# Seven products of a group as two PSUM chains and one bank, with ScalarE copies between them

### What is the reference?

```python
h = rmsnorm(x, norm_w[l])
proj = jnp.einsum('bsd,de->bse', h, w_in[l])            # 4096 -> 18432
u_p, z_p, u_c, b_c, c_c, z_c, g_logit = jnp.split(proj, SPLIT_POINTS, axis=-1)
y_pool = causal_multiscale_pool(u_p, pool_w[l], pool_scale[l]) * jax.nn.silu(z_p)
y_conv = causal_gated_shortconv(u_c, b_c, c_c, conv_w[l], conv_b[l]) * jax.nn.silu(z_c)
br = jnp.einsum('bsnc,ncd->bsnd', jnp.stack([y_pool, y_conv], axis=2), w_branch[l])
gates = jax.nn.sigmoid(g_logit.reshape(b, s, N_BRANCHES, d) + gate_b[l])
merged = jnp.sum(gates * br, axis=2)
x = x + jnp.einsum('bsd,de->bse', merged, w_out[l])
return rmsnorm(x, final_norm_w)
```

### Which lines change?

The order of the products becomes M3, M1, M4, M2, M5, M6, M7. M3, M2 and M6 run on in one bank ("U"), M4, M5 and M7 in another ("W"), and M1 has a bank of its own ("R"). After M3, M4, M2 and M5 ScalarE copies the running value out, and M1 too: five copies in place of three, and the next product of a chain starts once the copy of the last is made. VectorE makes the results in five operations in place of six, of which three read only SBUF. So that every part of the chain has the right sign, the sums of weights and of tokens for M3, M4, M6 and M7 are made with the opposite sign. The halo gets bank 5 and the pooling's mix banks 5 and 7. The functions of ScalarE, the operations of VectorE and the loads of the weight blocks are put in a new order, and the scratch space of the software DMA is set to 8192.

```diff
+ORDER = [M3, M1, M4, M2, M5, M6, M7]
+AT = {_m: _i for _i, _m in enumerate(ORDER)}
+CHAIN = {M3: "U", M2: "U", M6: "U", M4: "W", M5: "W", M7: "W", M1: "R"}
+BANKS = ({"U": 0, "R": 2, "W": 1}, {"U": 3, "R": 4, "W": 6})
+HALO_BANK, MIX_BANK = 5, 7
...
-RAW = {"22": 0, "21": 1, "12": 2, "11": 3}
-RAW_ORDER = ("22", "21", "12", "11")
+RAW = {"22": 0, "12": 1, "11": 2, "21": 3}
+RAW_ORDER = ("22", "12", "11", "21")
...
-    nc = bass.Bass("TRN2", target_bir_lowering=False)
+    nc = bass.Bass("TRN2", target_bir_lowering=False, dynamic_dma_scratch_size=8192)
...
-        S3 = [SV[:, 0 * TH:1 * TH], SV[:, 3 * TH:4 * TH]]
-        S1 = [SV[:, 1 * TH:2 * TH], SV[:, 4 * TH:5 * TH]]
-        S4 = [SV[:, 2 * TH:3 * TH], SV[:, 5 * TH:6 * TH]]
+        S3 = SV[:, 6 * TH:7 * TH]
+        S1 = [SV[:, 0 * TH:1 * TH], SV[:, 3 * TH:4 * TH]]
+        S4 = [SV[:, 1 * TH:2 * TH], SV[:, 4 * TH:5 * TH]]
+        S2 = [SV[:, 2 * TH:3 * TH], SV[:, 5 * TH:6 * TH]]
+        S5 = [SV[:, 7 * TH:8 * TH], SV[:, 8 * TH:9 * TH]]
...
                 t.wait_ge(t3_made, g + 1)
-                bank_free(g, "A")
-                product(g, M3, "A", True, ("21", 0, True, pe_h21) if halo else None)
+                bank_free(g, "U")
+                product(g, M3, True, ("21", 0, True, pe_h21) if halo else None)
                 t.wait_ge(t1_made, g + 1)
-                bank_free(g, "C")
-                product(g, M1, "C", True, ("11", 0, False, None) if halo else None)
+                bank_free(g, "R")
+                product(g, M1, True, ("11", 0, False, None) if halo else None)
+                t.wait_ge(t4_made, g + 1)
+                bank_free(g, "W")
+                product(g, M4, True, ("12", 1, True, pe_h12) if halo else None)
+                loaded(g, "11")
+                t.wait_ge(s3_copied, g + 1)
+                product(g, M2, False, ("22", 1, False, pe_halo) if halo else None)
                 loaded(g, "22")
-                bank_free(g, "B")
-                if g >= 1 and has_halo(g - 1):
-                    t.wait_ge(hb_copied, HALOS_BEFORE[g])
-                product(g, M5, "B", True, ("12", 1, True, pe_h12) if halo else None)
+                t.wait_ge(s4_copied, g + 1)
+                product(g, M5, False)
+                t.wait_ge(t6_made, g + 1)
+                t.wait_ge(s2_copied, g + 1)
+                product(g, M6, False)
                 t.wait_ge(t7_made, g + 1)
-                t.wait_ge(s1_copied, g + 1)
-                product(g, M7, "C", False, ("22", 1, False, pe_halo) if halo else None)
-                t.wait_ge(t4_made, g + 1)
-                bank_free(g, "D")
-                product(g, M4, "D", True)
-                t.wait_ge(t6_made, g + 1)
-                t.wait_ge(s3_copied, g + 1)
-                product(g, M6, "A", False)
-                loaded(g, "11")
-                t.wait_ge(s4_copied, g + 1)
-                product(g, M2, "D", True)
+                t.wait_ge(s5_copied, g + 1)
+                product(g, M7, False)
...
             for g in range(NG):
                 i = g % 2
+                before = GROUPS[g - 1][0] if g else None
+                if before in ("zp", "zc", "cc"):
+                    functions(g - 1)
                 copies_free(g)
-                a.wait_ge(pe_prod, NT * g + M3 + 1)
-                a.activation(out=S3[i], in_=bank(g, "A")[:, 0:TH], func=AF.Copy).then_inc(s3_copied, 1)
-                a.wait_ge(pe_prod, NT * g + M1 + 1)
-                a.activation(out=S1[i], in_=bank(g, "C")[:, 0:TH], func=AF.Copy).then_inc(s1_copied, 1)
-                kind, n = GROUPS[g]
-                if g >= 1:
+                if g:
+                    a.wait_ge(y_made, g)
+                a.wait_ge(pe_prod, NT * g + AT[M3] + 1)
+                a.activation(out=S3, in_=bank(g, "U")[:, 0:TH], func=AF.Copy).then_inc(s3_copied, 1)
+                a.wait_ge(pe_prod, NT * g + AT[M1] + 1)
+                a.activation(out=S1[i], in_=bank(g, "R")[:, 0:TH], func=AF.Copy).then_inc(s1_copied, 1)
+                if before in ("wh", "wo"):
                     functions(g - 1)
+                a.wait_ge(pe_prod, NT * g + AT[M4] + 1)
+                a.activation(out=S4[i], in_=bank(g, "W")[:, 0:TH], func=AF.Copy).then_inc(s4_copied, 1)
+                if g:
+                    final_weights(g - 1)
+                a.wait_ge(pe_prod, NT * g + AT[M2] + 1)
+                a.activation(out=S2[i], in_=bank(g, "U")[:, 0:TH], func=AF.Copy).then_inc(s2_copied, 1)
+                a.wait_ge(pe_prod, NT * g + AT[M5] + 1)
+                a.activation(out=S5[i], in_=bank(g, "W")[:, 0:TH], func=AF.Copy).then_inc(s5_copied, 1)
                 if has_halo(g):
-
-                    if kind == "up" and n % 2:
-                        a.wait_ge(pl_fixed, 2 * n)
-                    elif kind == "up" and n:
-                        a.wait_ge(conv_y, 4 * n)
-                    elif kind == "uc" and n % 2 == 0:
-                        a.wait_ge(pl_fixed, 2 * (n + 2))
-                    elif kind == "uc":
-                        a.wait_ge(conv_y, 4 * n)
-                    elif kind == "cc" and n:
-                        a.wait_ge(cv_made, 6 * n)
-                    a.wait_ge(pe_halo, HALOS_BEFORE[g] + 1)
-                    for ch, copied in ((0, ha_copied), (1, hb_copied)):
-                        to = hc[:, ch * HALO:(ch + 1) * HALO] if kind == "cc" else padded(WA, ch)[:, 0:HALO]
-                        a.activation(out=to, in_=halo_bank(g)[:, ch * HALO:(ch + 1) * HALO],
-                                     func=AF.Copy).then_inc(copied, 1)
-                a.wait_ge(pe_prod, NT * g + M4 + 1)
-                a.activation(out=S4[i], in_=bank(g, "D")[:, 0:TH], func=AF.Copy).then_inc(s4_copied, 1)
-                if g >= 1:
-                    final_weights(g - 1)
+                    halo_copies(g)
+                if before in ("gt", "gh"):
+                    functions(g - 1)
             functions(NG - 1)
...
+            def y_sum(g):
+                v.wait_ge(s3_copied, g + 1)
+                v.wait_ge(s4_copied, g + 1)
+                add(S4[g % 2], S4[g % 2], S3).then_inc(y_made, 1)
+
+            def c21(g):
+                area_free(g)
+                v.wait_ge(s2_copied, g + 1)
+                v.wait_ge(y_made, g + 1)
+                sub(dest(g, 1, 0), S2[g % 2], S4[g % 2]).then_inc(c21_made, 1)
+
             def c12(g):
-                area_free(g)
-                v.wait_ge(s3_copied, g + 1)
-                v.wait_ge(pe_prod, NT * g + M5 + 1)
-                add(dest(g, 0, 1), bank(g, "B")[:, 0:TH], S3[g % 2]).then_inc(c12_made, 1)
+                v.wait_ge(s5_copied, g + 1)
+                sub(dest(g, 0, 1), S5[g % 2], S4[g % 2]).then_inc(c12_made, 1)
+
+            def c22(g):
+                v.wait_ge(s1_copied, g + 1)
+                v.wait_ge(pe_prod, NT * g + AT[M6] + 1)
+                v.wait_ge(c12_made, g + 1)
+                sub(dest(g, 1, 1), S1[g % 2], bank(g, "U")[:, 0:TH]).then_inc(c22_made, 1)
 
             def c11(g):
-                v.wait_ge(s4_copied, g + 1)
-                v.tensor_tensor(out=D2, in0=S4[g % 2], in1=bank(g, "B")[:, 0:TH], op=ALU.subtract).then_inc(d2_made, 1)
-                v.wait_ge(pe_prod, NT * g + M7 + 1)
-                v.wait_ge(d2_made, g + 1)
-                add(dest(g, 0, 0), bank(g, "C")[:, 0:TH], D2).then_inc(c11_made, 1)
-
-            def c21_c22(g):
-                v.wait_ge(pe_prod, NT * g + M2 + 1)
-                v.wait_ge(s1_copied, g + 1)
-                v.tensor_tensor(out=S1[g % 2], in0=S1[g % 2], in1=bank(g, "D")[:, 0:TH],
-                                op=ALU.subtract).then_inc(d1_made, 1)
-                add(dest(g, 1, 0), bank(g, "D")[:, 0:TH], S4[g % 2]).then_inc(c21_made, 1)
-                v.wait_ge(d1_made, g + 1)
-                add(dest(g, 1, 1), bank(g, "A")[:, 0:TH], S1[g % 2]).then_inc(c22_made, 1)
+                v.wait_ge(pe_prod, NT * g + AT[M7] + 1)
+                v.wait_ge(c22_made, g + 1)
+                sub(dest(g, 0, 0), S1[g % 2], bank(g, "W")[:, 0:TH]).then_inc(c11_made, 1)
...
             for g in range(NG):
+                last_squares = g and GROUPS[g - 1][0] in ("wh", "wo")
                 if g:
-                    c21_c22(g - 1)
+                    c11(g - 1)
+                    first_use(g - 1)
+                    if not last_squares:
+                        second_use(g - 1)
+                if g + 1 < NG:
+                    sums_first(g + 1)
+                if last_squares:
+                    second_use(g - 1)
+                y_sum(g)
+                if g + 1 < NG:
+                    sum_t4(g + 1)
                 if has_halo(g):
                     sum_t7(g)
-                if g:
-                    first_use(g - 1)
+                    sum_t6(g)
+                c21(g)
+                if g + 1 < NG and not has_halo(g + 1):
+                    sum_t7(g + 1)
+                    sum_t6(g + 1)
                 c12(g)
```

(143 more changed lines are left out.)

39 lines of the change are left out of this document (17 added, 22 removed).

### What did one profiled run look like?

How to read it: one execution, slowest core, us unless ns; L and a number is a source line. 1 busy time by engine, 2 the same in 40 slices (tenths; PEclk the granted TensorE clock), 3 DMA queues, 4 the chain that set the end, 5 groups by cost and what they waited for, 6 DMA issues and landing times.

```text
span 2926.0 us, 40052 instructions; the slowest of 8 cores (2920.2 to 2926.0 us)
## 1 busy us (share of the span) xinstructions
PE 2806.7 (96%) x14492; PEld 1305.9 (45%) x14492; DVE 1744.5 (60%) x2353; ACT 514.9 (18%) x750; POOL 369.1 (13%) x685
## 2 busy tenths in 40 slices
PE   0999999999999999999999999999999999999995
PEld 0444444444444444444444444444444443444444
DVE  7854555545574555645543443334789999866637
ACT  4501111111101111011111111111211111222221
POOL 0001111111110111111111111101111111100031
PEclk9999999999999999999999999999999999999997
DMA  9568779787887879788799999964977779787799
GB/s 267 89 117 141 122 122 136 127 138 128 128 130 139 121 122 140 119 134 122 128 161 163 163 166 161 164 131 149 301 236 222 225 223 300 224 188 176 184 300 318
DMA packets 173469, 499.22 MB, mean 171 GB/s; under 512 B 14944, under 2 KB 75744, under 8 KB 160096
## 3 DMA queue, kind: packets, MB, share of 16 engines
q0 software_dynamic: 85904, 307.28, 61.4%
q1 hardware_dynamic: 87376, 189.40, 19.8%
HBM read 638.57 MB, written 147.46 MB: 269 GB/s over the span
## 4 chain that ended last, share of the span: by engine, by line
PE 91%; DVE 4%; DMA 2%; issue 1%; SPq 1%; ACT 0%; DVEq 0%; ACTq 0%
PE ps L462 86%; PE ps L488 2%; PE ps L574 2%; DMA BIG<-x 1%; PE ps L553 1%; DVE BIG L795 1%; DVE BIG L789 1%; DMA BIG<-gate_hold 1%; SPq L1253 1%; PE ps L457 0%; DVE SV L789 0%; SPq L1286 0%; DVE WR L789 0%; DVE STG L789 0%; DVE WR L792 0%
## 5 line engine op out<-in xcount | busy, mean ns | idle before, releaser
L462 PE MATMUL ps<-BIG,WR 128*128 128x512 bf16 x11984 | 2631.6, 379 | 10.2 <-DVE WR L792 7.7
L462 PEld LDWEIGHTS ps<-BIG,WR 128*128 128x128 bf16 x11984 | 1167.9, 98 | 1428.1 <-issue 18.5
L789 DVE TENSOR_TENSOR WR<-WR 128x2048 bf16<-128x2048 bf16 (+1 forms) x387 | 392.3, 1036 | 39.9 <-PE ps L457 38.0
L789 DVE TENSOR_TENSOR BIG<-ps,SV 128x512 f32<-128x512 f32 x292 | 194.5, 687 | 336.6 <-PE ps L462 324.9
L1410 POOL DMA_DIRECT2D WR<-win x300 | 159.2, 533 | 1695.5 <-PE ps L462 1603.5
L792 DVE TENSOR_TENSOR WR<-WR 128x2048 bf16<-128x2048 bf16 (+1 forms) x258 | 266.7, 1034 | 0.0
L740 ACT ACTIVATE SV<-ps 128x512 f32<-128x512 f32 x129 | 77.0, 597 | 1051.5 <-PE ps L462 1051.5
L457 PE MATMUL ps<-hh,WR 128*128 128x16 bf16 x1536 | 261.4, 170 | 0.0
L879 DVE TENSOR_TENSOR SV<-SV,ps 128x512 f32<-128x512 f32 x129 | 88.5, 686 | 282.4 <-ACT SV L764 282.4
L764 ACT ACTIVATE SV<-ps 128x512 f32<-128x512 f32 x129 | 77.0, 597 | 716.6 <-PE ps L462 716.6
L887 DVE TENSOR_TENSOR SV<-SV,ps 128x512 f32<-128x512 f32 x129 | 88.3, 685 | 171.7 <-PE ps L462 171.7
(11 more groups left out here) (112 smaller groups left out, 965.4 us busy)
## 6 DMA issues: line engine op xcount, KB each, us to landing
WR<-win POOLq DMA_DIRECT2D x300, 512.0 KB, 8.2
wbr_half<-wbr POOLq DMA_DIRECT2D x64, 512.0 KB, 12.8
WR<-wbr_half POOLq DMA_DIRECT2D x128, 256.0 KB, 6.5
BIG<-x SPq DMA_DIRECT2D x27, 1024.0 KB, 14.6
gate_hold<-BIG SPq DMA_DIRECT2D x27, 1024.0 KB, 5.7
WR<-wo POOLq DMA_DIRECT2D x40, 512.0 KB, 10.0
BIG<-gate_hold SPq DMA_DIRECT2D x17, 1024.0 KB, 12.6
ys_hold<-STG SPq DMA_DIRECT2D x16, 896.0 KB, 19.4
```

Source lines behind the costliest of these rows:

```text
L462: ins = t.matmul(bank(g, name)[:, 0:TH], w[:, k * 128:(k + 1) * 128], operand(g, m, k), start=fresh and k == 0, stop=k == K - 1, skip_grou ...
L789: return v.tensor_tensor(out=out, in0=in0, in1=in1, op=ALU.add)
```

### How long did it take before?

| | before |
|---|---|
| median of 3 executions | 2930.96 us (2928.78 to 3456.51) |
| the profiled execution | 2927.53 us, span 2926.0 us on its slowest core |
| spans of the 8 cores | 2920.2 to 2926.0 us |
| TensorE busy | 2806.7 us, 96% of the span |
| VectorE busy | 1744.5 us, 60% |
| ScalarE busy | 514.9 us, 18% |
| GpSimd busy | 369.1 us, 13% |
| the chain that ended last | TensorE 91%, VectorE 4%, DMA 2% |

### Faster or slower?

The edit hardly moved the run time (+0.41%).

The changed kernel takes 2943.25 us (median of 19 executions, lowest 2941.25) beside 2930.99 us for the kernel before on the same chips: a ratio of 1.0041, 95% interval 1.003 to 1.0052, so 12 us slower. In some executions one die or both ran at a lower clock; the ratios leave these out, the medians do not and can stand 1 to 2 us higher for them.

What follows compares the result with a forecast made beforehand. The prediction took TensorE's unchanged matmul time as the bound, with the other engines mostly off the path. Its terms, 2931 + 3 - 4 + 2.5 + 0.5, were given as about 2932 us, range 2920 to 2948.

Steps and rivals of the forecast that it cites:

- the pooling groups: Around the widest window's pooling, M6's weight sum was to come 1.7 us later, and as much at most one pair earlier: 3 us more.
- the branch groups: From 2300 to 2620 us, fewer VectorE operations ahead of the next sums were to win 3 to 5 us of TensorE's idle 7.7.
- the start of the output groups: In two half-size output groups, ScalarE's squares and scalings between awaited copies were to cost 1 to 1.5 us each: 2.5 us more.
- the tail: At the kernel's end, weights asked for up to three products later were to cost 0 to 2 us, entered as 0.5.
- TensorE sets the pace and its work doesn't change: Whole kernel: the main matmul's 2631.6 us over 11984 instructions cannot shrink, as the change keeps their number.
- The danger named as strongest: In 44 half-size groups, three copy links each 0.5 us late would cost 66 us, giving 2997 us; slower end given 0.03.
- the step that failed: In two half-size output groups, ScalarE squares and scales between copies that TensorE waits for: 2.5 us more.
- The 27 us in hand: At the kernel's end, the slack claimed for weights asked for up to three products later, with a cost of 0 to 2 us.

### Why the time came out 11 us above the forecast, inside its range

The forecast added a cost of 3 us in the pooling groups, a gain of 4 us in the branch groups, a cost of 2.5 us at the start of the output groups and 0.5 us in the tail to 2931 us. These terms make 2933 us and not the 2932 that it gave. Measured, they are 3.4, 1.4, 10.1 and 0.5 us, and the kernel takes 2943.25 us where the kernel before takes 2930.99.

- **TensorE sets the pace and its work doesn't change.** Right. A full group takes 24.17 us in both kernels, 112 matmuls at 215.8 ns. The Trainium skill ("TensorE: Matmul & The Clock Gate", section "Back-to-back issue gap") gives 512 / 2.4 + 2.5 ns, about 216 ns, for an isolated matmul of 512 columns and about 131 ns for one in a stream with its weight loads. The stream of this kernel agrees with the first figure and not with the second. So 62 us less on VectorE (89 were reckoned) and 150 us more on ScalarE (154 reckoned) are worth nothing by themselves, and only waits count.
- **Copies between products in half-size groups.** The danger named as strongest, three links per group each 0.5 us late, 66 us in all, did not come: of the 32 half-size groups ahead of the last branch groups every one takes 12.09 us in both kernels, but for one pair of 12.36 and 11.81 us that evens out. A product of 8 matmuls lasts 1.73 us and a copy 0.60 us, and ScalarE had waited 1.13 us for each product's end, so the copy starts at once, and one more product runs before the next one of its chain.
- **Squares of ScalarE between the copies: the step that failed.** The forecast was 2.5 us, for the length of the squares and scalings of ScalarE in two half-size output groups. Measured at the output groups' start: 10.1 us, of which 3.7 us in those two and 6.4 us in the first full group, which the forecast left out. It is the main cause of the measured slowdown. Two things bring it about. Between the end of M1, behind which the squares start, and the product that needs the copy of M4 behind them, four products ran before the change and two run now (13.8 and 6.9 us in a full group). And the change moved VectorE's adding of the squares behind the weight sums of the next group. So a load that lands late, which held up nothing of TensorE's before, now goes through weight sum, adding, square and copy to M5: TensorE waited 5.98 us there on the slowest core and 3.1 to 5.9 us on the others. With the squares and their adding behind the copies for the half-size groups' squares alone, the kernel took 2932.29 us in place of 2943.25. With the adding alone put ahead of the weight sums, the first full group was back at 24.2 us from 30.6, and of the 10.1 us 2.9 stayed: these are the part that the forecast had in mind.
- **The pooling groups.** Right in place and kind, and near in size partly by luck: 3 us forecast, 3.4 us measured (1.0 in the third pooling pair, 2.4 in the fourth). In the fourth pair VectorE's weight sum for M6 was to come 1.7 us later. TensorE's wait for it grew by 0.7 us only, from 2.47 to 3.21. The rest is the clock, which the forecast left out: after the wait it fell to 0.50 on six cores, and in the kernel before on two. With the sums for M6 and M7 ahead of the next group's, the kernel took 2937.32 us, 6 us less, as even the wait of the kernel before went.
- **The branch groups: mis-sized.** 3 to 5 us were to be won, 1.4 us were in the median of the cores, and that is not clear of the cores' spread (88.8 to 96.8 us for this part after the change, 94.3 to 97.2 before). On the slowest cores the step was even lost: 95.6 us before and 96.8 after. VectorE's relief shows at first: the groups br 26, 27 and 28 of the slowest core in the kernel before, 12.4, 11.8 and 13.1 us, became 12.09 each. But in the groups behind VectorE waits for gates that come back from memory, and hands that wait on (start us, length us, engine, line, what; in brackets the idle time before; L824 multiplies by the gates, L821 is a weight sum):

```profile
2452.72 2.50 DVE L824 TENSOR_TENSOR BIG<-BIG,SV 128x512 f32<-128x512 f32 x4 [6.15 <-DMA BIG<-gate_hold]
...
2460.75 0.68 DVE L821 TENSOR_TENSOR WR<-WR 128x1024 bf16<-128x1024 bf16 x1
...
2461.79 3.15 PE L474 MATMUL ps<-BIG,WR 128*128 128x512 bf16 x7 [6.83 <-DVE WR L821]
```

  In the kernel before this load had landed (at 2447.0 us) when VectorE came to it (at 2448.9). Here it lands at 2452.6 us and VectorE comes 2.3 us sooner, so VectorE waits for 6.15 us, and behind it TensorE for 6.83 us. So most of the wait is a later load. Counted from the start of M1's copy in the same group, it lands between 1.6 us ahead and 1.1 us behind on the eight cores of the kernel before, and between 3.1 us ahead and 6.1 us behind on those of the changed one. Why it spreads was not tried. The forecast took a VectorE busy for 280 of 320 us as the limit of this part, while from 2450 to 2500 us the DMA engines were busy for a share of 0.99 before and 0.97 after.
- **The tail.** Right in size: 0 to 2 us forecast for weights that are asked for later, 0.5 us measured. The 27 us in hand that it reckoned with stand in no row and were not measured.
- **The scratch space of the software DMA**, halved by the change, was not weighed, and needed no weighing: the kernel before with it alone took 2929.42 us, ratio 1.0.

### What carries over to other kernels?

When a product is moved earlier in a chain, look at everything that its copy's engine does ahead of that copy, and follow that to its own waits: a short side task (four squares of 0.62 us) costs little by its own length (2.9 us here with the scalings) and much once one of its inputs hangs, over another engine's program order, on a load (7.2 us here). Put side tasks behind the last copy that the bottleneck waits for, and sums that it needs in this group ahead of sums for the next. And relief of a busy engine is worth only what the wait behind it leaves: look at what ends its idle time in that stretch, not at its busy share.

### What did the hardware show that was not expected?

- **A wait can cost more than itself, by the clock.** The stretches around the long wait of the slowest core (from:to and length in us, busy time of TensorE's matmuls, its weight loads, VectorE, ScalarE and GpSimd, granted clock, DMA share, GB/s):

```profile
2564.00:2581.00 17.00, 16.89 (x78) 7.64 (x80) 8.42 (x11) 2.42 (x5) 1.94 (x4) 1.00 0.95 207
2581.00:2587.30 6.30, 0.37 (x2) 0.00 (x0) 3.71 (x6) 1.84 (x4) 0.00 (x0) 0.85 0.56 111
2587.30:2592.30 5.00, 4.95 (x12) 1.75 (x13) 4.39 (x6) 2.47 (x3) 0.00 (x0) 0.50 0.43 184
2592.30:2600.00 7.70, 7.65 (x36) 3.48 (x36) 1.98 (x3) 0.60 (x1) 1.59 (x3) 1.00 0.57 169
```

  After 5.98 us without work TensorE runs at 1.2 GHz (granted clock 0.50) for 5 us: 13 weight loads, which take 2.8 us at 215.8 ns each, so 2.2 us are lost on top. The Trainium skill ("TensorE: Matmul & The Clock Gate", section "What's actually happening") has the clock throttled when idle and released by activity, with these two levels; the trace agrees. Behind the wait of 3.21 us in the fourth pooling pair the clock fell to 0.50 on six cores and stayed at 1.00 on two: the step is 30.0 us on the six and 28.4 us on the two. In the kernel before the wait of 2.47 us there was followed by 0.50 on two cores (29.2 us) and by no fall on six (27.6 us).
- **VectorE is no faster when it reads SBUF alone.** A difference of two 128x512 f32 operands took 687 ns with one of them in PSUM and 687 ns with both in SBUF. So moving three of the five operations off PSUM saved nothing by itself.
